# Two transformer blocks on one core: x turned in two halves around the next chunk, and one post norm in another order

## The chip, the cores and the metric

The kernel runs on one core of a Trainium2 chip. The metric is the device time of one execution in microseconds (us). TensorE multiplies matrices and turns tiles (a transpose is a product with the identity), VectorE and ScalarE work on rows and evict PSUM, GpSimd casts and presets, and SyncE issues the loads.

## The reference, cut to what matters

Two blocks run one after the other on x, 256 rows of 2048, all in float32. Each has a mixer (the first: latent attention beside gated linear attention; the second: two kinds of attention beside a convolution, with 16 meta rows put ahead of x) and a gated feed-forward layer. Around each stands the same pattern:

```
h = rms_norm(x, g_pre) [* (1 + scale) + shift]     # first block only: modulation from c
o = mixer_or_ffn(h)                                # begins with h @ w
x = x + [gate *] rms_norm(o, g_post)
```

So between the last product of one stage and the first of the next lie a post norm (a row's mean square over 2048 columns, then the residual sum), a pre norm of the new x, and the transposition of h, since the next product contracts over the 2048 columns.

## The kernel before, in words

**Products.** A float32 product is done as three: weights and x are each split in a rounded part and a rest (`whi`, `wlo`, `xh`, `xl`), and `xh*whi + xl*whi + xh*wlo` is summed in PSUM. Weights arrive in units of 128 x 2048 numbers (1 MB) in a ring of four buffers (`raw`). A unit has two halves; `split_hi` (L430, ScalarE) rounds a half into `whi`, `split_lo` (L442, VectorE) takes the rest into `wlo`; there are four slots of each, so four halves can be split ahead. The semaphore `used` counts halves that TensorE is done with, `raw_done` halves that are split, `hi_ready` halves that are rounded.

**Chunks.** `chunk` (L527) computes four (in one place three) tiles of output over all 16 tiles k of x. It has eight parts h, each with one weight half and two tiles k (24 or 18 products, L541 to L543). With `x_split` given, parts 0, 2, 4 and 6 wait until four more tiles of x are split. The function takes one call `behind`, made after one part. `pe_ffn` (L992) runs chunks of the feed-forward layer in pairs (gate, up) in a loop, then the slabs of the down projection (L554).

**The gap between two stages.** The change touches three: the first between the first mixer's output projection and the first feed-forward layer (n = 1), the second between that layer and the second block's first projection (n = 2, with 16 meta rows as a third row block), the third between the second mixer and its feed-forward layer (n = 3, with two meta rows). In each:
- VectorE multiplies the two row blocks of o by the gain (`dve_gained`, L1569), then does the post norm (`dve_post`, L1576) and writes x. ScalarE takes the mean squares (`act_row_stats`, L630 the square with its row sum, L631 the root).
- ScalarE takes x's own mean squares (`act_norm_stats`), VectorE writes the normed rows (`dve_normed_row`, L656).
- TensorE turns the normed rows (`pe_turn_rows`, L671) into PSUM, tile k into bank k mod 8: first eight tiles row block by row block, then tile by tile as banks come free. When twelve tiles are evicted (banks 0 to 3 free again), it goes on to the chunk, which writes banks 0 to 3.
- ScalarE evicts the sixteen tiles one after the other into `xf` (`act_turned`, L683), and only then goes on to the splits of the next halves (h = 4 and up, `act_pairs` or a plain loop; in the feed-forward layers a loop is entered there).
- VectorE splits x in four groups of four tiles (`dve_split_x`, L693 and L694), in two gaps with the first four weight halves' rests between the groups, and only then goes on to `split_lo` of half 4.

In the first gap the output projection ends with `last_slabs` (L582): all slabs of row block 0, then all of row block 1, so that VectorE can begin with row block 0 (`rows_done`) while TensorE is at row block 1. VectorE multiplies both row blocks by the gain first, and does both post norms after that. ScalarE squares row block 0, splits two weight halves, squares row block 1, splits two more, and then takes x's two mean squares.

Every engine runs its instructions in the order in which they are written; semaphores order the engines among each other. No planner is involved.

Of the kernel before, what the change touches and what calls it, by code (L numbers as in the profile page):

```python
# [259 lines left out]
def two_blocks_kernel(nc, a, out):  # L260
# [266 lines left out]
    def chunk(u, w, b0, c0, c1, at=in_row, n0=0, nf=4, width=CW, i=0, nu=0, x_split=None,  # L527
              behind=None):


        for h in range(8):
            s = (w + h) % SLOTS
            pe.wait_ge(raw_done, 2 * (u + at(n0 + h // 2)) + h % 2 + 1 + i * (2 * nu))
            if x_split is not None and h % 2 == 0:
                pe.wait_ge(sem("x_split"), x_split + h // 2 + 1)
            for kk in range(2):
                k = 2 * h + kk
                for f in range(nf):
                    o = pb[:, b0 + f, 0:c1 - c0]
                    t = slice(kk * width + f * P, kk * width + (f + 1) * P)  # L540
                    mm(o, whi[:, s, t], xh[:, k, c0:c1], start=(k == 0), stop=False)  # L541
                    mm(o, whi[:, s, t], xl[:, k, c0:c1], start=False, stop=False)  # L542
                    last = mm(o, wlo[:, s, t], xh[:, k, c0:c1], start=False, stop=(k == KT - 1))  # L543
            last.then_inc(used, 1)
            if behind is not None and h == behind[0]:
                behind[1]()

# [85 lines left out]

    def act_norm_stats(n, ready):
        rows = [(t, row[2]) for t, row in enumerate(pre_rows(n))]
        if n > 1:
            rows = rows[1:] + rows[:1] * (n - 2)
        act_row_stats(n, rows, ready)

# [12 lines left out]
    def dve_normed_row(n, t):  # L652
# [3 lines left out]
        dve.tensor_scalar(to, src, rstd[0:r, n, t:t + 1], None, ALU.mult).then_inc(sem("normed"), 1)  # L656

    def pe_turn_rows(n):

        rows = pre_rows(n)  # L660
        rows = rows[1:] + rows[:1] if n == 3 else rows

        order = [(k, j) for j in range(len(rows)) for k in range(8)]
        order += [(k, j) for k in range(8, KT) for j in range(len(rows))]
        for k, j in order:
            if k == 0:
                pe.wait_ge(sem("normed"), NORMED_AT[n] + j + 1)
            if k > 7 and j == 0:
                pe.wait_ge(sem("turned_out"), KT * n + k - 7)
            r, c, _, src = rows[j]  # L670
            turn = pt(pb[:, k % 8, c:c + r], src[:, k * P:(k + 1) * P], kc[0:r, K_ID:K_ID + r])  # L671
            if j == len(rows) - 1:
                turn.then_inc(sem("turned"), 1)

        pe.wait_ge(sem("turned_out"), KT * n + (12 if n else KT))

    def act_turned(n, width, scale=None, shift=None):

        for k in range(KT):
            act.wait_ge(sem("turned"), KT * n + k + 1)  # L680
            sc = 1.0 if scale is None else scale(k)
            bi = 0.0 if shift is None else shift(k)
            act.activation(xf[:, k, 0:width], pb[:, k % 8, 0:width], ACT.Identity, scale=sc, bias=bi)\  # L683
               .then_inc(sem("turned_out"), 1)
# [307 lines left out]
    def pe_ffn(b, u, w, st, ada_rows=None):  # L992
# [5 lines left out]
        for g, n in enumerate(GROUPS):  # L998
            if g:
                pe.wait_ge(sem("part_done"), 4 * (2 * b + g) - 2)  # L1000

            def pair(i, u=u, w=w, c=c, gated=gated, at=in_row, nu=8):
                pe.wait_ge(*gated(i))
                chunk(u, w, 0, *gate_cols, at, 0, i=i, nu=nu, x_split=None if g else 8 * b)
                pe.wait_ge(sem("h_done"), c + i)
# [4 lines left out]
            if b == 0 and g == 1:  # L1010
# [5 lines left out]
                ada_rows(gateF, 0)  # L1016
                pe.wait_ge(sem("gate_out"), 1)
            else:
                with pe.Fori(0, n) as i:
# [927 lines left out]
    def _(_pe):  # L1947
# [43 lines left out]

        chunk(U_WIN2X, W_WIN2X, 0, 0, T2, nf=3, width=3 * P, x_split=4)
        with pe.Fori(0, 5) as i:
# [7 lines left out]
        for c in range(4):  # L2001
            at_least(pe, sem("oT_out"), c - 1)
            chunk(U_WOUT2 + 4 * c, W_WOUT2 + 8 * c, 4 * (c % 2), 0, NQ, behind=None if c else (FH // 2 - 1, pe_turn_yd))
        for k in range(KT):
# [17 lines left out]
    def _(_act):  # L2022
# [98 lines left out]
        for h in range(4, 8):  # L2121
            split_hi(U_WOUT + 2 * (h // 2), W_WOUT + h, h % 2, 3, 8, 8)
        act_row_stats(4, [(0, pb[:, 0:4, :])], lambda t: (sem("o_taken"), POST_AT[4] + 1))
        first_hi(U_FFN, W_FFN, hs=(0, 1))
        act_row_stats(4, [(1, pb[:, 4:8, :])], lambda t: (sem("o_taken"), POST_AT[4] + 2))
        first_hi(U_FFN, W_FFN, hs=(2, 3))
        act_norm_stats(1, lambda t: (sem("post4"), t + 1))
        act.wait_ge(raw_done, 2 * U_FFN)
# [52 lines left out]
    def _(_dve):  # L2181
# [66 lines left out]
        for t in range(NT):  # L2248
            dve.wait_ge(*((used, W_FFN) if t else (sem("rows_done"), 1)))
            dve_gained(4, pb[:, 4 * t:4 * t + 4, :], by_bank(adaA[:, :]), by_bank(xs[:, t, :]))  # L2250
        for t in range(NT):
            dve_post(4, t, xs[:, t, :], x[:, t, :], (sem("o_taken"), POST_AT[4] + t + 1), t + 1)
# [16 lines left out]
        post_ffn(5)  # L2269
        for t in range(3):  # L2270
            dve_normed_row(2, t)
# [82 lines left out]
```

## Time and profile before

| | |
|---|---|
| time, median of 3 runs | 2489.42 us (2488.79 to 2492.36) |
| the profiled execution's own time | 2487.22 us |
| its span, first to last instruction | 2485.2 us |
| TensorE busy | 2329.9 us, 94% of the span |
| VectorE, ScalarE, GpSimd busy | 1536.9, 1086.1 and 117.4 us |
| mean granted TensorE clock | 0.968 of full speed |

All times in the rows are microseconds from the start of the span. A row of the timeline has the start, the time taken, engine, line, operation, output<-inputs with shapes, and a count; the bracket is the engine's idle time before it and what ended that.

### The profile page before, as it was taken

Reading aid. Unit: us, or ns where it says so; the run is one execution under the profiler, and the core shown is the slowest. Engines: PE = TensorE matmul, PEld = TensorE weight load, DVE = VectorE, ACT = ScalarE, POOL = GpSimd, SP = SyncE. Lnnn points to the kernel's source line nnn. Section 1 sums busy time; section 2 is a strip of 40 time slices with the busy share of each in tenths; the row PEclk is TensorE's granted clock in tenths of the full one; section 3 lists DMA queues with packets and bytes.
Section 4 is the critical chain, followed back from the end, with each engine's and each line's share of the span. In section 5 each row is a group of like instructions: output and inputs, shape, how many; then the busy total and the mean of one; then the engine's idle time right before and its main releaser. Section 6 shows DMA issues by size and latency. Waiting matters only on the chain.

```text
span 2485.2 us, 41767 instructions
## 1 busy us (share of the span) xinstructions
PE 2329.9 (94%) x16338; PEld 2169.7 (87%) x16338; DVE 1536.9 (62%) x1724; ACT 1086.1 (44%) x1255; POOL 117.4 (5%) x246
## 2 busy tenths in 40 slices
PE   3999879799999999999899998997999999999997
PEld 3899658799998899988699995797999988999976
DVE  7988788655554477644644994446655644566545
ACT  5463343544434344443544335345444433344433
POOL 0000012000001100001100000000000011000010
PEclk9999989899999999999899997698999999999999
DMA  9988659555555578845464551153555555555552
GB/s 396 421 327 324 250 193 388 180 187 186 185 186 190 198 256 288 283 163 193 137 189 154 195 175 34 52 187 108 181 185 181 177 184 195 186 177 185 186 184 104
DMA packets 162949, 506.35 MB, mean 204 GB/s; under 512 B 8110, under 2 KB 12494, under 8 KB 134046
## 3 DMA queue, kind: packets, MB, share of 16 engines
q1 hardware_dynamic: 161536, 500.28, 57.3%
q0 software_dynamic: 752, 3.47, 0.5%
q10 hardware_dynamic: 576, 1.44, 0.2%
q8 instruction: 57, 0.93, 0.1%
q14 instruction: 28, 0.23, 0.0%
HBM read 503.06 MB, written 2.10 MB: 203 GB/s over the span
## 4 chain that ended last, share of the span: by engine, by line
PE 85%; DVE 6%; DMA 4%; ACT 3%; issue 2%; SPq 0%; ACTq 0%; DVEq 0%
PE pb L554 22%; PE pb L541 18%; PE pb L543 18%; PE pb L542 18%; DMA raw<-w_in 3%; DVE raw L453 1%; PE pb L520 1%; PE pb L521 1%; PE pb L522 1%; PE pb L671 1%; DVE wlo L483 1%; DVE x L1576 1%; DMA raw<-w_ada 1%; DVE wlo L442 1%; PE pb L1060 1%
## 5 line engine op out<-in xcount | busy, mean ns | idle before, releaser
L442 DVE TENSOR_TENSOR wlo<-raw,whi 128x1024 fp32r<-128x1024 f32 (+1 forms) x716 | 866.3, 1220 | 768.3 <-ACT whi L430 768.1
L430 ACT ACTIVATE whi<-raw 128x1024 fp32r<-128x1024 f32 (+1 forms) x716 | 748.3, 1054 | 1086.7 <-PE pb L543 711.2
L541 PE MATMUL pb<-xh,whi 128*128 128x256 f32 (+2 forms) x3760 | 1067.0, 284 | 6.1 <-DVE xl L1767 2.5
L543 PE MATMUL pb<-xh,wlo 128*128 128x256 f32 (+2 forms) x3760 | 1066.0, 284 | 0.0
L542 PE MATMUL pb<-xl,whi 128*128 128x256 f32 (+2 forms) x3760 | 1065.9, 283 | 0.0
L541 PEld LDWEIGHTS pb<-xh,whi 128*128 128x128 f32 x3760 | 712.5, 189 | 7.5 <-DVE xl L1767 2.8
L542 PEld LDWEIGHTS pb<-xl,whi 128*128 128x128 f32 x3760 | 713.9, 190 | 0.0
L543 PEld LDWEIGHTS pb<-xh,wlo 128*128 128x128 f32 x3760 | 712.5, 189 | 0.0
L554 PE MATMUL pb<-whi,stg 128*128 128x512 f32 x1664 | 449.2, 391 | 24.4 <-DVE wlo L442 16.3
L554 PEld LDWEIGHTS pb<-whi,stg 128*128 128x128 f32 x1664 | 313.3, 189 | 92.6 <-issue 17.5
L554 PE MATMUL pb<-wlo,stg 128*128 128x512 f32 x832 | 257.3, 391 | 0.0
L554 PEld LDWEIGHTS pb<-wlo,stg 128*128 128x128 f32 x832 | 156.9, 189 | 32.8
L453 DVE CUSTOM_DVE_ANT_0 raw<-raw,gateF,bcol 128x2048 f32<-128x2048 f32 x47 | 111.3, 2384 | 6.3 <-DMA raw<-w_ada 5.9
L602 POOL CAST stg<-hTh 128x256 fp32r x88 | 35.7, 406 | 1453.5 <-PE pb L543 1065.6
L492 PE MATMUL pb<-xh,whi 128*128 128x256 f32 (+1 forms) x256 | 73.3, 286 | 14.9 <-DVE wlo L483 8.5
L671 PE MATMUL pb<-kc,xs 128*128 128x128 f32 x128 | 28.2, 382 | 56.9 <-ACT xs L2038 31.8
L2301 DVE SCALAR_TENSOR_TENSOR zT<-upad,colv,zT x180 | 75.5, 478 | 0.0
L671 PEld LDWEIGHTS pb<-kc,xs 128*128 128x128 f32 x128 | 22.2, 201 | 59.0 <-issue 54.1
L493 PE MATMUL pb<-xl,whi 128*128 128x256 f32 (+1 forms) x256 | 72.5, 283 | 0.0
L494 PE MATMUL pb<-xh,wlo 128*128 128x256 f32 (+1 forms) x256 | 72.4, 283 | 0.0
L520 PE MATMUL pb<-xh,whi 128*128 128x256 f32 x240 | 68.5, 286 | 4.1 <-DVE wlo L442 4.1
L521 PE MATMUL pb<-xl,whi 128*128 128x256 f32 x240 | 68.0, 283 | 0.0
(368 smaller groups left out, 1733.5 us busy)
## 6 DMA issues: line engine op xcount, KB each, us to landing
raw<-w_ada SPq DMA_DIRECT2D x79, 1024.0 KB, 6.6
raw<-w_ffn_gate SPq DMA_DIRECT2D x44, 1024.0 KB, 5.2
raw<-w_ffn_up SPq DMA_DIRECT2D x44, 1024.0 KB, 5.2
raw<-w_ffn_down SPq DMA_DIRECT2D x44, 1024.0 KB, 4.8
raw<-w_gate SPq DMA_DIRECT2D x44, 1024.0 KB, 5.1
raw<-w_up SPq DMA_DIRECT2D x44, 1024.0 KB, 5.1
raw<-w_down SPq DMA_DIRECT2D x44, 1024.0 KB, 4.7
raw<-w_in SPq DMA_DIRECT2D x40, 1024.0 KB, 5.0
```

The source lines that it names most:

```text
L430: act.activation(to, src, ACT.Copy).then_inc(hi_ready, 1)
L442: dve.tensor_tensor(to, src, hi, ALU.subtract).then_inc(raw_done, 1)
L453: return dve.tensor_tensor_reduce(unit, unit, csb[:, :], g, b, ALU.mult, ALU.add, to)
L492: mm(o, whi[:, s, wt], xh[:, k, 0:SEQ], start=(k == 0 and n % 2 == 0), stop=False, skip_group_check=True)
L520: mm(o, whi[:, s, t], xh[:, k, 0:SEQ], start=(k == 0 and f % 2 == 0), stop=False, skip_group_check=True)
L521: mm(o, whi[:, s, t], xl[:, k, 0:SEQ], start=False, stop=False, skip_group_check=True)
L541: mm(o, whi[:, s, t], xh[:, k, c0:c1], start=(k == 0), stop=False)
L542: mm(o, whi[:, s, t], xl[:, k, c0:c1], start=False, stop=False)
L543: last = mm(o, wlo[:, s, t], xh[:, k, c0:c1], start=False, stop=(k == KT - 1))
L554: last = mm(pb[:, 4 * t + 2 * hh + c, :], stg[:, s, part, t * P:(t + 1) * P], wt[:, ws, c * CW:(c + 1) * CW], start=first and part == 0 an ...
L671: turn = pt(pb[:, k % 8, c:c + r], src[:, k * P:(k + 1) * P], kc[0:r, K_ID:K_ID + r])
L2301: op = dve.scalar_tensor_tensor(acc, src, wt, acc, ALU.mult, ALU.add)
```

## The change

- `chunk` takes a table of calls, one for each part named in it (`behind[h]`), in place of one call.
- `pe_turn_rows(n)` for n > 0 turns eight tiles only and waits for all eight to be evicted; they lie in banks 4 to 7 and 0 to 3 (`turn_bank`). `pe_turn_more(n)` gives two calls for the next chunk: after part 1 tiles 8 to 11 are turned, after part 3 tiles 12 to 15 (once tiles 8 to 11 are evicted), all in banks 4 to 7.
- In the feed-forward layers the loop's first pair is written out ahead of the loop, with these calls in its gate chunk.
- In the first gap VectorE does row block 0's gain and post norm, then row block 1's. Row block 1's gain waits for ScalarE's statistics of row block 1, and these wait for TensorE's last slab and no longer for the gain. A square root of a zeroed column is put ahead of ScalarE's statistics. ScalarE's splits of the first four weight halves move: two between x's two mean squares, two behind them.
- In the second gap the normed rows are written and turned in the order row block 0, meta rows, row block 1.

`act_turned` reads the new banks; the order of ScalarE's evictions and splits, and of VectorE's, is otherwise as it was.

```diff
@@ chunk
-            if behind is not None and h == behind[0]:
-                behind[1]()
+            if behind is not None and h in behind:
+                behind[h]()
@@ act_norm_stats
-    def act_norm_stats(n, ready):
+    def act_norm_stats(n, ready, behind_first=lambda: None):
...
-        act_row_stats(n, rows, ready)
+        act_row_stats(n, rows[:1], ready)
+        behind_first()
+        act_row_stats(n, rows[1:], ready)
+    def turn_bank(n, k):
+        if n == 0:
+            return k % 8
+        return 4 + k if k < 4 else k - 4 if k < 8 else 4 + k % 4
+    def turn_rows_of(n):
+        rows = pre_rows(n)
+        return rows if n < 2 else rows[1:] + rows[:1] if n == 3 else [rows[1], rows[0], rows[2]]
+    def turn(n, k, row, last):
+        r, c, _, src = row
+        p = pt(pb[:, turn_bank(n, k), c:c + r], src[:, k * P:(k + 1) * P], kc[0:r, K_ID:K_ID + r])
+        if last:
+            p.then_inc(sem("turned"), 1)
     def pe_turn_rows(n):
...
+        rows = turn_rows_of(n)
+        for j, row in enumerate(rows):
+            pe.wait_ge(sem("normed"), NORMED_AT[n] + j + 1)
+            for k in range(8):
+                turn(n, k, row, j == len(rows) - 1)
+        if n == 0:
...
+        else:
+            pe.wait_ge(sem("turned_out"), KT * n + 8)
+    def pe_turn_more(n):
+        def four(k0, ready):
+            pe.wait_ge(sem("turned_out"), KT * n + ready)
+            rows = turn_rows_of(n)
+            for k in range(k0, k0 + 4):
+                for j, row in enumerate(rows):
+                    turn(n, k, row, j == len(rows) - 1)
+        return {1: lambda: four(8, 4), 3: lambda: four(12, 12)}
@@ pe_ffn
+            elif g == 0:
+                pair(0, behind=pe_turn_more(2 * b + 1))
+                with pe.Fori(1, n) as i:
+                    pair(i)
@@ TensorE, second gap
-        chunk(U_WIN2X, W_WIN2X, 0, 0, T2, nf=3, width=3 * P, x_split=4)
+        chunk(U_WIN2X, W_WIN2X, 0, 0, T2, nf=3, width=3 * P, x_split=4, behind=pe_turn_more(2))
@@ ScalarE, first gap
-        act_row_stats(4, [(0, pb[:, 0:4, :])], lambda t: (sem("o_taken"), POST_AT[4] + 1))
-        first_hi(U_FFN, W_FFN, hs=(0, 1))
-        act_row_stats(4, [(1, pb[:, 4:8, :])], lambda t: (sem("o_taken"), POST_AT[4] + 2))
+        act.activation(stat[:, 4, 3:4], stat[:, 4, 3:4], ACT.Sqrt, bias=eps)
+        act_row_stats(4, [(t, pb[:, 4 * t:4 * t + 4, :]) for t in range(NT)],
+                      lambda t: ((used, W_FFN) if t else (sem("o_taken"), POST_AT[4] + 1)))
+        act_norm_stats(1, lambda t: (sem("post4"), t + 1), lambda: first_hi(U_FFN, W_FFN, hs=(0, 1)))
         first_hi(U_FFN, W_FFN, hs=(2, 3))
-        act_norm_stats(1, lambda t: (sem("post4"), t + 1))
         act.wait_ge(raw_done, 2 * U_FFN)
         act_turned(1, SEQ, lambda k: mods[:, 3, k:k + 1], lambda k: mods[:, 2, k:k + 1])
@@ VectorE, first gap
         for t in range(NT):
-            dve.wait_ge(*((used, W_FFN) if t else (sem("rows_done"), 1)))
+            dve.wait_ge(*((sem("rms"), RMS_AT[4] + 2) if t else (sem("rows_done"), 1)))
             dve_gained(4, pb[:, 4 * t:4 * t + 4, :], by_bank(adaA[:, :]), by_bank(xs[:, t, :]))
-        for t in range(NT):
             dve_post(4, t, xs[:, t, :], x[:, t, :], (sem("o_taken"), POST_AT[4] + t + 1), t + 1)
@@ VectorE, second gap
-        for t in range(3):
+        for t in (1, 0, 2):
             dve_normed_row(2, t)
```

## Rows read from the trace of the kernel before

**Rows 1.** The page's part 4, the chain that ended last, shares of the span.

```profile
PE 85%; DVE 6%; DMA 4%; ACT 3%; issue 2%; SPq 0%; ACTq 0%; DVEq 0%
```

**Rows 2.** Waits of the whole run: engine, line, releaser, us, times, longest.

```profile
ACT whi L430 <- PE pb L543: 711.2, 414, 4.1
...
PE pb L671 <- DVE xs L656: 25.0, 3, 14.2
...
PE pb L671 <- DVE xms L656: 11.3, 1, 11.3
```

**Rows 3.** Timeline of ScalarE, first gap.

```profile
446.71 1.88 ACT L630 ACTIVATE xf<-pb 128x2048 f32<-128x2048 f32 x1 [6.42 <-DVE xs L1569]
...
448.70 1.28 ACT L631 ACT_TABLE_LOAD   x1
449.99 0.29 ACT L631 ACTIVATE stat<-stat,epsc 128x1 f32<-128x1 f32 x1
...
462.93 7.41 ACT L683 ACTIVATE xf<-pb,mods 128x256 f32<-128x256 f32 x16 [2.15 <-PE pb L671]
470.35 1.28 ACT L430 ACT_TABLE_LOAD   x1
473.68 1.06 ACT L430 ACTIVATE whi<-raw 128x1024 fp32r<-128x1024 f32 x1 [2.04 <-PE pb L543]
```

**Rows 4.** Timeline of VectorE, first gap.

```profile
449.82 2.29 DVE L1569 TENSOR_TENSOR xs<-pb,adaA 128x2048 f32<-128x2048 f32 x1 [3.15 <-PE pb L554]
...
454.81 2.35 DVE L1576 SCALAR_TENSOR_TENSOR x<-xs,rstd,x 128x2048 f32<-128x2048 f32 x1
...
461.01 1.29 DVE L656 TENSOR_SCALAR xs<-x,rstd 128x2048 f32<-128x2048 f32 x1
...
464.89 0.69 DVE L693 CAST xh<-xf 128x1024 fp32r<-128x1024 f32 x1 [0.33 <-ACT xf L683]
465.62 1.23 DVE L694 TENSOR_TENSOR xl<-xf,xh 128x1024 fp32r<-128x1024 f32 x1
```

**Rows 5.** Timeline of TensorE, first gap.

```profile
460.29 6.89 PE L671 MATMUL pb<-kc,xs 128*128 128x128 f32 x32 [10.51 <-DVE xs L656]
469.04 0.36 PE L541 MATMUL pb<-xh,whi 128*128 128x256 f32 x1 [1.86 <-ACT xf L683]
```

**Rows 6.** Timeline of ScalarE, second gap.

```profile
1229.83 6.17 ACT L683 ACTIVATE xf<-pb,colv 128x272 f32<-128x272 f32 x16 [2.80 <-PE pb L671]
```

**Rows 7.** Timeline of VectorE, second gap.

```profile
1228.86 1.82 DVE L442 TENSOR_TENSOR wlo<-raw,whi 128x768 fp32r<-128x768 f32 x2
1231.49 0.73 DVE L693 CAST xh<-xf 128x1088 fp32r<-128x1088 f32 x1 [0.80 <-ACT xf L683]
1232.25 1.29 DVE L694 TENSOR_TENSOR xl<-xf,xh 128x1088 fp32r<-128x1088 f32 x1
```

**Rows 8.** Timeline of TensorE, second gap.

```profile
1235.03 0.37 PE L541 MATMUL pb<-xh,whi 128*128 128x272 f32 x1
```

**Rows 9.** Timeline of VectorE, third gap.

```profile
1714.14 1.23 DVE L694 TENSOR_TENSOR xl<-xf,xh 128x1032 fp32r<-128x1032 f32 x1
```

**Rows 10.** Timeline of TensorE, third gap.

```profile
1716.75 0.36 PE L541 MATMUL pb<-xh,whi 128*128 128x258 f32 x1 [0.20 <-ACT xf L683]
```

**Rows 11.** Busy by stretch, turns alone: length, PE, PEld, granted clock, DMA, GB/s.

```profile
466.05:466.60 0.55, 0.55 (x6) 0.47 (x5) 1.00 0.73 164
```

**Rows 12.** Timeline of ScalarE, third gap.

```profile
1711.79 5.98 ACT L683 ACTIVATE xf<-pb,colv 128x258 f32<-128x258 f32 x16 [3.18 <-PE pb L671]
1717.79 1.28 ACT L430 ACT_TABLE_LOAD   x1
```

**Rows 13.** Busy by stretch: length, PE, PEld, DVE, ACT, POOL, granted clock, DMA, GB/s.

```profile
467.20:469.00 1.80, 0.00 (x0) 0.00 (x0) 1.80 (x2) 1.80 (x5) 0.00 (x0) 1.00 1.00 387
469.50:472.80 3.30, 3.30 (x18) 3.30 (x17) 3.23 (x5) 2.12 (x3) 0.00 (x0) 0.50 0.76 210
472.90:476.20 3.30, 3.30 (x30) 3.30 (x30) 3.00 (x3) 1.06 (x1) 0.00 (x0) 1.00 0.25 95
```

More of the change, by code:

```diff
@@ L656, in dve_normed_row @@
         dve.tensor_scalar(to, src, rstd[0:r, n, t:t + 1], None, ALU.mult).then_inc(sem("normed"), 1)
-    def pe_turn_rows(n):
[L660 to L675, printed above, removed]
+    def turn_bank(n, k):
[10 more added lines that the diff above has]
+            p.then_inc(sem("turned"), 1)
+    def pe_turn_rows(n):
+        rows = turn_rows_of(n)
[4 more added lines that the diff above has]
+        if n == 0:
+            for k in range(8, KT):
+                pe.wait_ge(sem("turned_out"), k - 7)
+                for j, row in enumerate(rows):
+                    turn(n, k, row, j == len(rows) - 1)
+            pe.wait_ge(sem("turned_out"), KT)
+        else:
[5 more added lines that the diff above has]
+            for k in range(k0, k0 + 4):
+                for j, row in enumerate(rows):
+                    turn(n, k, row, j == len(rows) - 1)
+        return {1: lambda: four(8, 4), 3: lambda: four(12, 12)}
     def act_turned(n, width, scale=None, shift=None):
@@ L682, in act_turned @@
             bi = 0.0 if shift is None else shift(k)
-            act.activation(xf[:, k, 0:width], pb[:, k % 8, 0:width], ACT.Identity, scale=sc, bias=bi)\
+            act.activation(xf[:, k, 0:width], pb[:, turn_bank(n, k), 0:width], ACT.Identity, scale=sc, bias=bi)\
                .then_inc(sem("turned_out"), 1)
@@ L1000, in pe_ffn, with pair @@
                 pe.wait_ge(sem("part_done"), 4 * (2 * b + g) - 2)
-            def pair(i, u=u, w=w, c=c, gated=gated, at=in_row, nu=8):
+            def pair(i, u=u, w=w, c=c, gated=gated, at=in_row, nu=8, behind=None):
                 pe.wait_ge(*gated(i))
-                chunk(u, w, 0, *gate_cols, at, 0, i=i, nu=nu, x_split=None if g else 8 * b)
+                chunk(u, w, 0, *gate_cols, at, 0, i=i, nu=nu, x_split=None if g else 8 * b,
+                      behind=behind)
                 pe.wait_ge(sem("h_done"), c + i)
@@ L2002, in _ @@
             at_least(pe, sem("oT_out"), c - 1)
-            chunk(U_WOUT2 + 4 * c, W_WOUT2 + 8 * c, 4 * (c % 2), 0, NQ, behind=None if c else (FH // 2 - 1, pe_turn_yd))
+            chunk(U_WOUT2 + 4 * c, W_WOUT2 + 8 * c, 4 * (c % 2), 0, NQ, behind=None if c else {FH // 2 - 1: pe_turn_yd})
         for k in range(KT):
```

## The prediction

> **What bounds the kernel now.** I read the chain of waits on the page first: TensorE holds 85% of it [rows 1]. The whole run's waits come next: ScalarE, which rounds each weight half before VectorE takes the rest, waits for TensorE 414 times, 711.2 us, while TensorE waits long in few places only, among them at the first turn of a stage (L671): 25.0 us in three waits, the longest 14.2, and one of 11.3 [rows 2]. Those are the gaps between blocks where x is normed, turned, evicted and split again; the change works on all three. Everything behind a gap is paced by TensorE, so what counts is when the first product (L541) starts and how many microseconds TensorE is held up within the chunk that follows. A chunk has eight parts (h 0 to 7), and four weight halves are split ahead of it; part 4 is the first that needs a new split.
>
> **Part 1: row 0's post norm early (first gap only).** Today ScalarE loads the square-root table after its first square, 1.28 us [rows 3]; the added square root of a zeroed column pulls that load into the wait before it, 6.42 us long [rows 3]. So row 0's statistics end at about 449.0 and VectorE's post norm of row 0 runs 449.2 to 451.6, beside row 1's last slab. But row 1's multiplication by the gain now waits for ScalarE's square of row 1 (1.88, 0.11 to its sum and 0.29 for the root, [rows 3]): it moves from 449.82 [rows 4] to 452.2, so row 1's post norm, behind that 2.29, a reciprocal and its own 2.35, ends at 456.95, against 457.16 today (454.81 + 2.35, [rows 4]). The gain there is 0.2. ScalarE's order buys more: only one pair of splits (2 x 1.06, [rows 3]) stands before x's row-1 square, which starts at 457.0; its root ends at 459.3 and the normed row 1 starts at 459.55 instead of 461.01 [rows 4].
>
> **Part 2: the chunk starts after eight tiles.** Each start waits for the eighth eviction and for the first split of x (a cast and a subtraction on VectorE).
> - First gap: turns of row 1 from 460.9 at 0.21 each (32 in 6.89, [rows 5]); ScalarE, free of its last splits at 461.2, evicts from 461.45, 7.41/16 = 0.46 apart [rows 3], and ends the eighth at 465.2. The split of the first four tiles waits for the fourth eviction (463.4) and ends at 465.4 (0.69 + 1.23 and the step between, [rows 4]). First product at 465.6, today 469.04 [rows 5]: 3.4 earlier.
> - Second gap: the new order (row 0, meta, row 1) brings the first eviction from 1229.83 [rows 6] to 1229.5, since row 1 is normed last either way. Fourth eviction 1231.1, then cast and subtraction, 0.73 + 1.29 [rows 7]: first product 1233.3 for 1235.03 [rows 8], 1.7 earlier.
> - Third gap: nothing ahead of the turns changes. The first split of x ends at 1714.14 + 1.23 = 1715.4 [rows 9], first product 1715.5 for 1716.75 [rows 10], 1.25 earlier.
> Sum: 6.35 us won.
>
> **Part 3: what the moved turns cost.** Today they lie in the wait for evictions. Moved, they stand in TensorE's own queue between products, where nothing hides them. A turn takes about 0.11 at the full clock (6 counted in 0.55, [rows 11]) and 0.21 at half. Four tiles are 8 turns in the first gap, 0.95 with a hand-over; with the third, narrow row 1.2 in each of the others. After part 1 that is all there is to pay: 3.35.
>
> After part 3 there is more. ScalarE's program still has all sixteen evictions in one piece ahead of the split for part 4, and VectorE's has all four splits of x ahead of it. Today the last eviction ends near 470.3 and ScalarE then waits 2.04 for TensorE to free a slot [rows 3], so the order is free. After the change tiles 12 to 15 are turned only when part 3 is done, so the last eviction, the last split of x and part 4's weights all queue behind that, with TensorE idle. Counted from the end of part 3:
> - First gap: first of the four tiles turned and its eviction begun at +0.45; the fourth ends at +2.4 (three steps of 0.46, and some 0.6 for one). Then the table load that stands between the evictions and L430's copy, 1.28, and the copy, 1.06 [rows 3]: +4.8. VectorE is done with the last split of x at +4.4 (cast and subtraction), then takes 1.23 for the rest of the weights, a subtraction as wide as x's [rows 4]: +6.1. Part 4 starts 6.15 late.
> - Second gap: fourth eviction ends at +2.2 (steps of 6.17/16, [rows 6]); no table load; the copy is done at +3.1, but VectorE does the last split of x first (some 1.95 for 0.73 and 1.29 pipelined) and then half a split pair, 1.82/2 [rows 7]: 5.2 late.
> - Third gap: as the first with evictions 5.98/16 apart and the same table load [rows 12]: 5.85 late.
> Sum 17.2, of which the turns are 3.35. With the first group of turns (3.35) TensorE is held 20.55 and starts 6.35 earlier: 14.2 us lost. Bounds for the second hold-ups: at least the turns (3.35) if the weights were ready, at most 17.2 plus a microsecond each for queueing; I take 17.2, every link being a row. Queued behind: loads into the ring's third and fourth buffers go out some 8 to 10 us later in the first gap. Their data is next wanted at part 12, more than 15 us after part 4 restarts, since a part is 24 products, 2.6 at 30 in 3.30 [rows 13], so I price it at 0; peeling the loop's first pass is 0 too, as its register instructions run ahead of the products (bounds -0.4 to +0.5 each, about the 0.5 that lies between the twelfth eviction's end and 469.04).
>
> **The clock.** TensorE's granted clock fell to half between 469.5 and 472.8, after it had stood without work from 467.2 to 469.0 [rows 13]. Equal stretches hold 18 products at half and 30 at full [rows 13]: such a fall costs 3.3 x 12/30 = 1.3 to 1.4 us. The first gap pays one today and will again. In the second and third gaps TensorE goes straight from turns to products today; the change opens an idle 2.5 and 3.4 us ahead of the first product, so I add one fall in each, and one behind each of the three second hold-ups (3.9 to 5.2 us idle): 5 x 1.4 = 7.0. Bounds 0 and 8 falls, 11.2.
> The Trainium skill (TensorE: Matmul & The Clock Gate, "What's actually happening") gives the slow level as the one an idle engine falls back to. If only a stretch with no work at all counted, none of the five would be sure and the sum would be 14.2 alone; the trace's fall behind the 1.8 us gap speaks against that reading.
> The Trainium skill (ScalarE: Activation LUTs, "Table sets: the hidden batching unit") has copies and identities in every table set and a load only before an activation that needs one. By that, no load would stand before L430's copy and the sum would be 2 x 1.28 less; here one does, at 470.35 and 1717.79, as a loop is entered.
>
> **Sum.** 14.2 + 7.0 = 21.2. The profiled execution took 2487.22 (span 2485.2): 2508.4. The median of the runs shown is 2.2 above it, so on that scale 2510.
>
> **The rivals.**
> - Two falls of the clock behind each second hold-up instead of one: 3 x 1.4 more, 2514.8. For it: TensorE does little for some 5 us, then restarts. Against: the fall behind 467.2 to 469.0 lasted one short stretch only.
> - No falls of the clock: 2489.4 + 14.2 = 2503.6. For it: turns keep TensorE partly busy. Against: the row at 469.5.
> - Not slower: the weights of part 4 come in time, so that the second hold-up is the turns alone. Mechanism: ScalarE gets to L430 before its last four evictions, or those come early enough. Then 2 x 3.35 - 6.35 = +0.35, with the two early falls +3.15: 2490 to 2492.6. It decides when the last eviction ends some 3.7 us ahead of part 3's end. For it: splits wait about 2 us in every part today. Against: program order, since the last turns come after part 3 on TensorE itself.
> - Faster: as before, and turning eight tiles lets the clock recover before the first products in the first gap, and the early falls don't come: 0.35 - 1.4 and up to 4 us from evictions that overlap better than I laid them out, about 2484. Nothing in the rows carries the 4 us.
> - The change does less than it says: row 0's post norm beside the slabs buys only 0.2 on VectorE (Part 1), because row 1's gain now waits for ScalarE. That is in the sum; if the whole first start gain fell away it would be 3.4 more.
>
> **How the numbers follow.** Forecast 0.62, two falls 0.10, no falls 0.14, not slower 0.09, faster 0.05. The likeliest case's own range is 2503 to 2516. The range over cases, 2500 to 2518, leaves out the last two and allows 3 us on either side for start gains and hand-overs. About 0.2%, 5 us, is what a measurement can tell: slower 0.62 + 0.10 + 0.14 = 0.86, same 0.09, faster 0.05.
>
> **What would show it.** TensorE's waits should list three new ones, 3.9 to 5.2 us, released by VectorE's L442 at part 4 of the first chunk behind each gap. First products should stand 3.4, 1.7 and 1.25 closer to the end of the slabs or turns before. ScalarE's sixteen evictions should come as eight, four and four. Half clock should show behind the second and third gap's first products. The forecast is wrong if part 4 starts within 2 us of the last turns, or if L430's copy for it runs before the last eviction.

## The result, and the profile after

The changed kernel takes 2515.68 us (median of 4 runs, 2513.41 to 2522.33), the kernel before beside it 2489.11; the ratio is 1.0107 with an interval of 1.0091 to 1.0123, that is 26.6 us slower (22.7 to 30.6). Forecast was 2510, 21.2 slower, in a range of 2500 to 2518. The profiled execution took 2513.41, its span 2511.4, which is 26.2 above the span before; the mean granted clock is 0.962.

The page's part 4 and one row of part 5, after, and that row before:

```profile
PE 82%; DVE 8%; DMA 5%; ACT 3%; issue 2%; ACTq 0%; DVEq 0%; SPq 0%
...
L541 PE MATMUL pb<-xh,whi 128*128 128x256 f32 (+2 forms) x3760 | 1072.3, 285 | 25.4 <-DVE wlo L442 13.5
```

```profile
L541 PE MATMUL pb<-xh,whi 128*128 128x256 f32 (+2 forms) x3760 | 1067.0, 284 | 6.1 <-DVE xl L1767 2.5
```

Against [rows 1] TensorE's share of the chain fell by three points and VectorE's rose by two: TensorE is waiting for VectorE where it did not. TensorE now stands idle 25.4 us ahead of products of L541 for 6.1 before, 13.5 of it for L442. TensorE's waits say where (engine, line, releaser, us, times, longest; three stretches, 440 to 500, 1205 to 1275 and 1690 to 1780):

```profile
PE pb L541 <- DVE wlo L442: 5.0, 1, 5.0
PE pb L541 <- DVE xl L725: 2.9, 1, 2.9
...
PE pb L541 <- DVE wlo L442: 3.5, 1, 3.5
PE pb L541 <- DVE xl L725: 2.4, 1, 2.4
...
PE pb L541 <- DVE wlo L442: 4.2, 1, 4.2
PE pb L541 <- DVE xl L725: 3.3, 1, 3.3
```

In each gap there is one wait for x's first split (L725, once L694) at the first product, and one new one for weights. TensorE's timeline has both in their places; the bracket is the idle time and its end:

```profile
464.50 0.37 PE L541 MATMUL pb<-xh,whi 128*128 128x256 f32 x1 [2.87 <-DVE xl L725]
...
471.75 1.03 PE L675 MATMUL pb<-kc,xs 128*128 128x128 f32 x8
...
478.29 1.04 PE L675 MATMUL pb<-kc,xs 128*128 128x128 f32 x8
484.32 0.58 PE L541 MATMUL pb<-xh,whi 128*128 128x256 f32 x1 [4.99 <-DVE wlo L442]
...
1239.28 0.56 PE L541 MATMUL pb<-xh,whi 128*128 128x272 f32 x1 [2.40 <-DVE xl L725]
...
1257.97 0.60 PE L541 MATMUL pb<-xh,whi 128*128 128x272 f32 x1 [3.54 <-DVE wlo L442]
...
1721.22 3.39 PE L675 MATMUL pb<-kc,xs 128*128 128x128 f32 x16 [14.17 <-DVE xs L658]
...
1728.53 0.55 PE L541 MATMUL pb<-xh,whi 128*128 128x258 f32 x1 [3.33 <-DVE xl L725]
...
1751.21 0.58 PE L541 MATMUL pb<-xh,whi 128*128 128x258 f32 x1 [4.19 <-DVE wlo L442]
```

The reader sees the turns (L675, once L671) in two groups between products in the first gap, and directly behind the second group the wait. What TensorE waits for stands in ScalarE's timeline, first, second and third gap:

```profile
460.43 3.75 ACT L714 ACTIVATE xf<-pb,mods 128x256 f32<-128x256 f32 x8 [0.25 <-PE pb L675]
472.17 1.93 ACT L714 ACTIVATE xf<-pb,mods 128x256 f32<-128x256 f32 x4 [7.98 <-PE pb L675]
478.71 1.93 ACT L714 ACTIVATE xf<-pb,mods 128x256 f32<-128x256 f32 x4 [4.61 <-PE pb L675]
480.65 1.28 ACT L430 ACT_TABLE_LOAD   x1
481.95 3.90 ACT L430 ACTIVATE whi<-raw 128x1024 fp32r<-128x1024 f32 x4
...
1252.88 2.08 ACT L714 ACTIVATE xf<-pb,colv 128x272 f32<-128x272 f32 x4 [4.57 <-PE pb L675]
1254.86 3.03 ACT L430 ACTIVATE whi<-raw 128x768 fp32r<-128x768 f32 x4
...
1745.49 2.04 ACT L714 ACTIVATE xf<-pb,colv 128x258 f32<-128x258 f32 x4 [5.86 <-PE pb L675]
1747.55 1.28 ACT L430 ACT_TABLE_LOAD   x1
1748.84 3.90 ACT L430 ACTIVATE whi<-raw 128x1024 fp32r<-128x1024 f32 x4
```

The sixteen evictions of [rows 3] in one group (7.41) have become eight, four and four. ScalarE stands idle 7.98 and 4.61 us between them, since program order keeps it from the splits of L430; then it does four splits in a row, late. VectorE does the same with its split of x and L442, here in the first gap, after the post norms of part 1 of the change:

```profile
448.39 2.35 DVE L1612 SCALAR_TENSOR_TENSOR x<-xs,rstd,x 128x2048 f32<-128x2048 f32 x1
451.18 2.29 DVE L1605 TENSOR_TENSOR xs<-pb,adaA 128x2048 f32<-128x2048 f32 x1 [0.44 <-ACT stat L631]
...
453.57 2.35 DVE L1612 SCALAR_TENSOR_TENSOR x<-xs,rstd,x 128x2048 f32<-128x2048 f32 x1
...
458.52 1.28 DVE L658 TENSOR_SCALAR xs<-x,rstd 128x2048 f32<-128x2048 f32 x1
...
481.40 1.23 DVE L725 TENSOR_TENSOR xl<-xf,xh 128x1024 fp32r<-128x1024 f32 x1
483.04 4.63 DVE L442 TENSOR_TENSOR wlo<-raw,whi 128x1024 fp32r<-128x1024 f32 x4 [0.41 <-ACT whi L430]
```

Row 0's post norm starts as the last slab does (448.35) and is beside it for 0.4 of its 2.35 us. Row 1's gain waits 0.44 for ScalarE, so row 1's post norm ends 7.57 behind the start of the last slab, 7.76 before: the 0.2 of the prediction. The normed row 1 starts at 458.52 for 461.01 [rows 4], 1.4 us earlier when counted from the last slab, which is itself 1.05 earlier in this trace. The clock by stretch (length, PE, PEld, DVE, ACT, POOL, granted clock, DMA, GB/s):

```profile
481.00:484.20 3.20, 0.00 (x0) 0.00 (x0) 2.75 (x4) 3.19 (x4) 0.00 (x0) 0.62 0.00 0
484.40:487.70 3.30, 3.30 (x16) 3.30 (x17) 3.27 (x3) 1.45 (x2) 0.00 (x0) 0.50 0.28 59
488.80:492.10 3.30, 3.30 (x31) 3.30 (x30) 1.23 (x1) 1.06 (x1) 0.00 (x0) 1.00 1.03 390
...
1258.10:1261.40 3.30, 3.30 (x15) 3.30 (x16) 2.42 (x3) 0.00 (x0) 3.30 (x6) 0.50 0.45 20
```

With TensorE empty from 481.0 to 484.2 the granted clock falls; the first 3.3 us of products behind the wait hold 16 products at half, where the same length holds 31 at full.

### The profile page after: what moved, and what is told of

Same layout as the page of the kernel before. It is cut to its first block, busy times and chain, and to the rows that moved or that the text cites. A ratio compares the mean times of both kernels' runs of the same rounds, so it can differ in the third digit from the quotient of the medians.

```text
span 2511.4 us, 41733 instructions
## 1 busy us (share of the span) xinstructions
PE 2340.3 (93%) x16338; PEld 2179.9 (87%) x16338; DVE 1536.4 (61%) x1724; ACT 1087.1 (43%) x1256; POOL 124.5 (5%) x246
## 3 DMA queue, kind: packets, MB, share of 16 engines
q8 instruction: 63, 1.03, 0.2%
## 4 chain that ended last, share of the span: by engine, by line
PE 82%; DVE 8%; DMA 5%; ACT 3%; issue 2%; ACTq 0%; DVEq 0%; SPq 0%
PE pb L554 19%; PE pb L541 18%; PE pb L543 18%; PE pb L542 18%; DMA raw<-w_in 3%; DMA raw<-w_out 2%; DVE wlo L442 1%; DVE raw L453 1%; PE pb L520 1%; PE pb L522 1%; PE pb L521 1%; PE pb L675 1%; DVE x L1612 1%; DMA sigc<-w_ada 1%; ACT whi L430 1%
## 5 line engine op out<-in xcount | busy, mean ns | idle before, releaser
L442 DVE TENSOR_TENSOR wlo<-raw,whi 128x1024 fp32r<-128x1024 f32 (+1 forms) x716 | 865.3, 1220 | 764.1 <-ACT whi L430 764.0
L430 ACT ACTIVATE whi<-raw 128x1024 fp32r<-128x1024 f32 (+1 forms) x716 | 747.4, 1053 | 1075.1 <-PE pb L543 698.3
L541 PE MATMUL pb<-xh,whi 128*128 128x256 f32 (+2 forms) x3760 | 1072.3, 285 | 25.4 <-DVE wlo L442 13.5
L541 PEld LDWEIGHTS pb<-xh,whi 128*128 128x128 f32 x3760 | 718.0, 191 | 27.6 <-DVE wlo L442 14.6
L675 PE MATMUL pb<-kc,xs 128*128 128x128 f32 x128 | 27.1, 363 | 66.5 <-DVE xs L658 34.7
L675 PEld LDWEIGHTS pb<-kc,xs 128*128 128x128 f32 x128 | 20.9, 190 | 68.6 <-issue 64.2
```

What stands on the lines that cost most here:

```text
L430: act.activation(to, src, ACT.Copy).then_inc(hi_ready, 1)
L442: dve.tensor_tensor(to, src, hi, ALU.subtract).then_inc(raw_done, 1)
L675: p = pt(pb[:, turn_bank(n, k), c:c + r], src[:, k * P:(k + 1) * P], kc[0:r, K_ID:K_ID + r])
```

## How the times of the gaps are compared

For every kernel below I took from its trace the time from the last slab before a gap (in the third gap: from the first turn) to the first product of part 7 of the chunk behind it. Before it is 41.03, 36.25 and 29.09 us. The table has the differences from that, their sum, and beside it what the timing says, (ratio - 1) x 2489. Each row's gaps come from one execution, and so do those of before; e12 below moves one gap by 2.1 us at unchanged code, so a difference of that size in one gap is not told apart from chance.

| kernel | gap 1 | gap 2 | gap 3 | sum | timed, with interval |
|---|---|---|---|---|---|
| changed | +5.4 | +10.7 | +11.3 | +27.4 | +26.6 (22.7 to 30.6) |
| turns after parts 0 and 1 (e1) | -1.8 | +4.7 | +5.3 | +8.2 | +4.2 (1.7 to 6.5) |
| turns after parts 1 and 2 (e2) | +2.2 | +6.0 | +6.7 | +14.9 | +16.4 (12.7 to 20.2) |
| two splits before the last evictions (e3) | -1.0 | +4.7 | +4.4 | +8.1 | +8.0 (5.0 to 10.7) |
| norms' order alone (e4) | -3.1 | +0.3 | +2.2 | -0.6 | -2.0 (-4.2 to 0.2) |
| e1, row block by row block (e5) | -1.8 | +3.0 | +3.1 | +4.3 | +3.5 (1.0 to 6.2) |
| changed, TensorE kept busy in gap 2 (e6) | +5.1 | +9.0 | +11.3 | +25.3 | +30.6 (26.6 to 34.8) |
| twelve tiles ahead (e7) | -2.7 | +3.2 | +2.3 | +2.8 | +4.5 (1.5 to 7.5) |
| the same, by row block (e8) | -2.6 | +2.4 | +2.4 | +2.1 | -1.0 (-4.2 to 2.2) |
| old norms, turns moved (e9) | +8.3 | +10.8 | +11.2 | +30.4 | +30.4 (26.6 to 34.1) |
| sixteen ahead in gap 1 (e10) | -4.9 | +0.5 | +2.2 | -2.1 | -5.0 (-7.7 to -2.2) |
| e10 with twelve ahead in gaps 2 and 3 (e11) | -4.9 | +1.8 | +2.6 | -0.4 | +1.5 (-0.7 to 3.7) |
| before, a second profile (e12) | -0.2 | -0.1 | +2.1 | +1.9 | one run each |

The sums follow the timing within 5.3 us, most within 3, so the three gaps hold nearly all of what the change does.

## The experiments

**e1, turns after parts 0 and 1.** My theory: the loss is the second hold-up, since the last turns are late and the splits for part 4 are queued behind their evictions on ScalarE and VectorE. The rival: it is made elsewhere, as by the loads going out later, so that moving the turns by two parts wouldn't matter.

```diff
-        return {1: lambda: four(8, 4), 3: lambda: four(12, 12)}
+        return {0: lambda: four(8, 4), 1: lambda: four(12, 12)}
```

> The changed kernel, with tiles 8 to 11 turned after part 0 and tiles 12 to 15 after part 1 of the next chunk (in place of parts 1 and 3). As many turns on TensorE as in the changed kernel. Theory 1 (part 4's weights come late, since ScalarE and VectorE have the last evictions and the last split of x ahead of them in program order): the last eviction begins two parts earlier (4.5 to 5.8 us), more than the three waits of 5.0, 3.5 and 4.2 us, so these waits go (-12.7) and the falls of the clock behind them too (three times about 2.2): 2515.7 - 19 = about 2496.5. Theory 2 (turns between products cost, by their own time and by the clock): as many turns, so 2515.7 within 2 us.

2494.12 against 2490.09 for before beside it, ratio 1.0017 (1.0007 to 1.0026). Its TensorE waits between 440 and 500 have no L442:

```profile
...
PE pb L541 <- DVE xl L725: 2.7, 1, 2.7
```

Two parts earlier and 22 of the 26.6 us are gone. The theory holds, the rival falls.

**e2, turns after parts 1 and 2.** The same edit with parts 1 and 2: the hold-up should shrink with the time that the turns are early.

> The changed kernel, with tiles 12 to 15 turned after part 2 in place of part 3 (tiles 8 to 11 after part 1 as before). Theory 1: each of the three waits at part 4 shrinks by one part (2.8, 2.3 and 2.9 us), to about 2.2, 1.2 and 1.3 us: -8.0, and some of the falls of the clock behind them go (0 to 6 us): 2502 to 2508. Theory 2: 2515.7 within 2 us.

2505.72, ratio 1.0066 (1.0051 to 1.0081), between e1 and the change. The wait for L442 is still there and shorter, 2.19 us in the first gap; 1.3 and 1.1 in the others:

```profile
482.81 0.39 PE L541 MATMUL pb<-xh,whi 128*128 128x256 f32 x1 [2.19 <-DVE wlo L442]
```

**e3, two splits before the last evictions.** The turns stay after parts 1 and 3; ScalarE and VectorE split halves 4 and 5 before they take tiles 12 to 15. This takes away the queue and leaves the late turns. Of the edit, ScalarE's part in the feed-forward layers (`rest` evicts tiles 12 to 15):

```diff
-        def body(i, at, nxt, within=None):
-            halves(4, 9, i, at)
+        def body(i, at, nxt, within=None, rest=None):
+            halves(4, 6, i, at)
+            if rest is not None:
+                rest()
+            halves(6, 9, i, at)
...
+        if rest is not None:
+            body(a0, at, lambda: halves(16, 20, a0, at), rest=rest)
+            a0 += 1
         with act.Fori(a0, a1 - 1) as i:
...
```

> The changed kernel with its turns where they are (after parts 1 and 3), but ScalarE and VectorE split the weights of parts 4 and 5 ahead of the last four evictions and the last split of x (for that the first pass of their loops in the feed-forward layers is written out). Theory 1: the three waits at part 4 (5.0, 3.5, 4.2 us) go with the falls behind them: about 2496, as with the earlier turns. Theory 2: only the order on ScalarE and VectorE changes, so 2515.7 within 2 us.

2496.8, ratio 1.0032 (1.002 to 1.0043). Its ScalarE timeline in the first gap:

```profile
473.44 1.93 ACT L714 ACTIVATE xf<-pb,mods 128x256 f32<-128x256 f32 x4 [8.69 <-PE pb L675]
475.25 2.02 ACT L430 ACTIVATE whi<-raw 128x1024 fp32r<-128x1024 f32 x2
479.97 1.93 ACT L714 ACTIVATE xf<-pb,mods 128x256 f32<-128x256 f32 x4 [2.70 <-PE pb L675]
481.78 2.96 ACT L430 ACTIVATE whi<-raw 128x1024 fp32r<-128x1024 f32 x3
```

The splits stand in the idle time ahead of 479.97, and TensorE has no wait for L442 in any of the three gaps. So it isn't the late turns that cost, but what was written behind them on two other engines: some 19 of 26.6 us.

**e4 and e9, the two halves of the change apart.** e4 is the kernel before with the first gap's new order of norms alone; e9 is the changed kernel without it. ScalarE's part of e9's edit:

```diff
-        act.activation(stat[:, 4, 3:4], stat[:, 4, 3:4], ACT.Sqrt, bias=eps)
-        act_row_stats(4, [(t, pb[:, 4 * t:4 * t + 4, :]) for t in range(NT)],
-                      lambda t: ((used, W_FFN) if t else (sem("o_taken"), POST_AT[4] + 1)))
-        act_norm_stats(1, lambda t: (sem("post4"), t + 1), lambda: first_hi(U_FFN, W_FFN, hs=(0, 1)))
+        act_row_stats(4, [(0, pb[:, 0:4, :])], lambda t: (sem("o_taken"), POST_AT[4] + 1))
+        first_hi(U_FFN, W_FFN, hs=(0, 1))
+        act_row_stats(4, [(1, pb[:, 4:8, :])], lambda t: (sem("o_taken"), POST_AT[4] + 2))
         first_hi(U_FFN, W_FFN, hs=(2, 3))
+        act_norm_stats(1, lambda t: (sem("post4"), t + 1))
...
```

> The kernel before with the first gap's new order of gains, post norms, statistics and weight splits alone; turns and chunk starts as before. Theory 1: first eviction about 1.5 us earlier (one pair of weight splits less ahead of x's second mean square), nothing else: 2489.1 - 1.5 = 2487.6. Rival: the new wait of row block 1's gain for ScalarE's statistics costs what the early post norm wins, or more: 2489 to 2491.

> The changed kernel with the order of the norms before both the first and the second gap as it was; only the turns are moved. Theory 1 (the norms' new order in the first gap is worth the 1.5 us by which its first product came earlier in the kernel with that order alone, and adds to the rest): 1 to 2 us above the changed kernel, about 27 to 29 us above the kernel before. Rival (the early post norm itself holds something up once the turns are moved): below the changed kernel, 24 us or less above the kernel before.

(The expectation of e9 names the second gap's order too; in the kernel that ran, that order stayed as in the change.) e4: 2488.38, ratio 0.9992 (0.9983 to 1.0001). In its trace the first product stands 18.10 behind the last slab for 19.64, and part 1 follows 2.91 later for 4.44 at half clock before: 3.1 us in the gap, of which the timing resolves none for sure. e9: 2519.51, ratio 1.0122 (1.0107 to 1.0137). Its first product stands 17.72 behind the last slab, 16.14 in the change, and the gap is 2.9 longer. The traces agree that the norms' order gains 1.5 at the start, or 3 with the clock, and adds to the rest; whether the clock's part belongs to that order or to the one execution is not shown. The intervals of e9 and the change overlap, so the timing alone does not show the gain.

**e5, row block by row block.** In e1 each moved group turns tile by tile, a 128-row turn next to a 16-row one in the second gap. Here all four tiles of one row block come first:

```diff
-            for k in range(k0, k0 + 4):
-                for j, row in enumerate(rows):
+            for j, row in enumerate(rows):
+                for k in range(k0, k0 + 4):
```

> Tiles turned after parts 0 and 1 as in the first experiment (2494.1), but four tiles at a time row block by row block, so that the narrow block's turns follow each other, in place of tile by tile. Theory 3 (the changed kernel's extra over the forecast comes in part from turns that change between 128 rows and 16 or 2 rows: 12 take 2.05 us where 1.2 was forecast): 0.8 us less for each of four groups, 2490.9. Rival (the 2.05 us are the evictions' pace or the hand-over from products): unchanged, 2494.

2493.89 against 2491.58, ratio 1.0014 (1.0004 to 1.0025), where 2490.9 was expected: the timing can't tell e5 from e1 (1.0007 to 1.0026). The trace can. Second gap, turns alone (length, PE, PEld, clock, DMA, GB/s), first the changed kernel, then e5:

```profile
1245.40:1247.60 2.20, 2.09 (x12) 1.41 (x12) 1.00 0.05 17
1252.10:1254.20 2.10, 2.05 (x12) 1.31 (x12) 1.00 0.00 0
```

```profile
1237.50:1238.90 1.40, 1.35 (x12) 1.15 (x12) 1.00 1.02 382
1241.10:1242.60 1.50, 1.41 (x12) 1.18 (x12) 1.00 0.00 0
```

The same twelve turns at the same clock take 2.05 to 2.09 us mixed and 1.35 to 1.41 grouped. The second and third gaps in e5's trace are 1.7 and 2.2 us shorter than in e1's. In the first gap, where all turns have 128 rows, eight take 1.03 or 1.04 in either order, so it is not the order of tiles and banks that costs.

**e6, TensorE kept busy.** The changed kernel with 30 turns whose result nobody reads behind tiles 12 to 15 in the second gap, to fill the wait for L442.

```diff
+        def extra(f):
+            f()
+            if n == 2:
+                for _ in range(30):
+                    pt(pb[:, 3, 0:P], xs[:, 0, 0:P], ident)
+
-        return {1: lambda: four(8, 4), 3: lambda: four(12, 12)}
+        return {1: lambda: four(8, 4), 3: lambda: extra(lambda: four(12, 12))}
```

> The changed kernel, with 30 more turns of one tile into an unused bank behind tiles 12 to 15 in the second gap alone, so that TensorE works through most of its 3.5 us wait for part 4. The turns' result is not used. Theory 4 (the slow clock behind part 4 comes from TensorE's idle wait there): the wait for weights ends as before, but parts 4 and 5 run at the full clock: 2.3 us less, about 2513.4. Rival (the fall does not depend on the wait, or the extra turns delay part 4): 2515.7 or above.

2519.26, ratio 1.0123 (1.0107 to 1.014): not below the change as expected. The trace of its second gap:

```profile
1257.80:1261.30 3.50, 3.48 (x31) 3.24 (x31) 2.70 (x3) 3.46 (x6) 0.62 (x3) 1.00 0.00 0
1261.50:1264.80 3.30, 3.26 (x25) 3.26 (x26) 2.59 (x3) 0.62 (x1) 3.30 (x6) 1.00 0.36 12
```

The hold-up is as long as before (part 3 to part 4 8.08, 8.07 in the change), but the products behind it run at the full clock: parts 4 and 5 take 2.39 and 2.25 for 4.25 and 2.79, 2.4 us less. So in this execution the clock behind the hold-up stayed up when TensorE had turns to do, and 2.4 us is the price of its fall there. That the total didn't follow is open: 2.4 us lies within what the two intervals leave, and the profiled execution (2514.41) is the fastest of five.

**e7 and e8, twelve tiles ahead.** If eight tiles ahead cost a hold-up, twelve ahead and the last four after part 0 should keep the earlier start and pay nothing: TensorE turns tiles 8 to 11 before the chunk as banks come free, and still starts after eight evictions. e8 turns the last four row block by row block.

```diff
+            for k in range(8, 12):
+                pe.wait_ge(sem("turned_out"), KT * n + k - 7)
+                for j, row in enumerate(rows):
+                    turn(n, k, row, j == len(rows) - 1)
             pe.wait_ge(sem("turned_out"), KT * n + 8)
...
-        return {0: lambda: four(8, 4), 1: lambda: four(12, 12)}
+        return {0: lambda: four(12, 12)}
```

> Twelve tiles turned ahead of the chunk, tiles 8 to 11 while TensorE waits for the first split of x (each behind the eviction that frees its bank); the chunk still starts after eight evictions, and tiles 12 to 15 are turned after part 0. All else as in the changed kernel. Theory 1 with theory 4: no wait at part 4, half the turns between products (about 5.1 us less than the first experiment's 2494.1), and less idle ahead of the first products, so fewer falls of the clock there: 2485 to 2489, under the kernel before (2490.1). Rival (turning early delays the first evictions or the start): 2490 or above.

> The kernel with twelve tiles turned ahead, its last four turned row block by row block. Theory 3: 0.8 us less in two gaps, 1.6 under the kernel with twelve tiles: 2483.5 to 2487.5. Rival: equal to it.

e7: 2494.52, ratio 1.0018 (1.0006 to 1.003), a miss: 2485 to 2489 was expected. e8: 2487.85, ratio 0.9996 (0.9983 to 1.0009), no different from before; the two intervals overlap, and by the gaps in the traces e8 is 0.7 below e7, where 1.6 was expected. In e8's second gap:

```profile
1231.50:1234.80 3.30, 3.30 (x17) 3.30 (x16) 3.27 (x4) 0.49 (x1) 0.00 (x0) 0.50 0.71 204
1237.50:1240.80 3.30, 3.30 (x29) 3.30 (x28) 2.36 (x3) 2.46 (x5) 0.28 (x3) 1.00 0.00 0
```

The first product comes 0.9 earlier behind the slabs (19.48 for 20.39), but the first part runs at half clock and takes 5.55 for 2.34, with a group of turns in it of 1.3. What the start gains is paid back at once.

**e10 and e11, sixteen tiles ahead in the first gap.** There a turned tile is 256 columns wide, so two fit a bank: all sixteen are turned ahead, no turn stands between products, and the chunk starts after eight evictions. e10 has this with the norms' new order and leaves gaps 2 and 3 as before; e11 takes e8's way there.

```diff
+    def turn_at(n, k):
+        if n != 1:
+            return k % 8, 0
+        return (4 + k, 0) if k < 4 else (k - 4, 0) if k < 8 else (4 + k % 4, (k - 8) // 4 * SEQ)
...
-            if k > 7 and j == 0:
+            if k > 7 and j == 0 and (n != 1 or k < 12):
...
-        pe.wait_ge(sem("turned_out"), KT * n + (12 if n else KT))
+        pe.wait_ge(sem("turned_out"), KT * n + (8 if n == 1 else 12 if n else KT))
```

> The kernel before with the first gap's new order of norms and, in the first gap alone, all sixteen tiles turned ahead of the chunk, the last eight two to a bank, so that the chunk starts after eight evictions and no turn stands between its parts; the second and third gaps as before. Theory 1 (the second hold-ups came from the moved turns and nothing else): no wait behind the first parts, first product about 18.1 - 2 = 16 us behind the last slab, 2 us below the kernel before. Rival (what is won at the start is paid back by first parts at half clock, as with twelve tiles ahead): first product earlier but the first part 2 us longer, within 0.5 us of the kernel with the norms' order alone, that is 0 to 1 below the kernel before.

> As the kernel with sixteen tiles ahead in the first gap, and in the second and third gaps twelve tiles are turned ahead, the last four after part 0, each group of four row block by row block. Theory 1 (in those gaps the earlier start is eaten by first parts at half clock): equal to the kernel with sixteen tiles in the first gap alone or up to 2 us above it. Rival (the earlier starts of 1 to 1.5 us count in full): 2 to 3 us below that kernel.

e10: 2486.0 against 2489.24, ratio 0.998 (0.9969 to 0.9991), the only kernel here whose interval lies below before. It overlaps that of e4 (0.9983 to 1.0001), which has the norms' order alone, so the timing does not show what the sixteen tiles add; by the traces it is 1.8 us in this gap. Its first gap:

```profile
460.55 1.94 PE L680 MATMUL pb<-kc,xs 128*128 128x128 f32 x8 [8.85 <-DVE xs L658]
462.82 3.87 PE L680 MATMUL pb<-kc,xs 128*128 128x128 f32 x24 [0.33 <-DVE xs L658]
467.59 0.36 PE L541 MATMUL pb<-xh,whi 128*128 128x256 f32 x1 [0.90 <-DVE xl L704]
```

32 turns run through, TensorE idles 0.90 where it idled 1.86 [rows 5], and the first product stands 16.27 behind the last slab for 19.64. Its first part takes 2.93, all at full clock. e11: 2491.12, ratio 1.0006 (0.9997 to 1.0015), above e10: the rival, that earlier starts in gaps 2 and 3 count in full, falls there too. It is more above than the 0 to 2 us expected, 5.1 by the medians; its gaps in the trace hold 1.7 of that, and where the rest comes from is not shown.

**e12, the kernel before once more.** In the traces of e4 and e10 the third gap, whose code is that of before, is 2.2 us longer than before. Is that an effect of the edits?

> The kernel before, unchanged, profiled once more: which of TensorE's half-clock stretches belong to the code and which come and go between executions. Reading 1 (they come and go): at least one of these differs from the first profile of it: the half-clock stretch behind the first gap's first product (3.4 us, first part 4.44), none behind the third gap's first product (first part 2.93), one of some 6 us in the second mixer. The time between the gaps' starts then moves by 1 to 3.5 us for each. Reading 2 (they are set by the code alone): all three as before, and the third gap's first part at 4.7 in the kernels with the norms' order and with sixteen tiles ahead is an effect of what those kernels change.

The second profile (execution 2490.91, span 2488.9) answers it. Its third gap's first product stands at 1718.74, and behind it:

```profile
1718.80:1722.10 3.30, 3.30 (x16) 3.30 (x16) 3.23 (x4) 1.76 (x2) 0.00 (x0) 0.50 0.02 5
```

In the first profile of before 3.3 us at the same place hold 28 products at clock 1.00 and the first part takes 2.93; here it takes 4.61:

```profile
1716.80:1720.10 3.30, 3.30 (x28) 3.30 (x29) 3.23 (x5) 2.47 (x5) 0.00 (x0) 1.00 0.02 5
```

The half-clock stretches behind the first gap's first product and in the second mixer (1504.0 to 1510.8) came again. So one of the three comes and goes between executions of the same code. e4 and e10 have the third gap's half clock too, so three of the four executions of that code do, and the profile that all the differences here start from is the one without. In e12 no wait stood ahead of it: TensorE had turned from 1709.49 with no idle over 0.13 us when its turns slowed down, at 1715.5:

```profile
1715.01 0.44 PE L671 MATMUL pb<-kc,xs 128*128 128x128 f32 x2
...
1715.53 0.65 PE L671 MATMUL pb<-kc,xs 128*128 128x128 f32 x2
```

## Why the prediction was right, and where its sizes were off

The sign, the place and the mechanism came out as forecast; 2515.68 lies in the likeliest case's own range, 5.7 above the forecast of 2510 (the sum itself, 2489.42 and 21.2, makes 2510.6). Term by term, by the starts of the same products in both traces:

| term | forecast | measured |
|---|---|---|
| earlier first products | -3.4, -1.7, -1.25: -6.35 | -3.5, -1.5, -1.5: -6.5 |
| turns after part 1 | 0.95, 1.2, 1.2: +3.35 | 0.9, 2.1, 2.4: +5.4 |
| end of part 3 to part 4 | 6.15, 5.2, 5.85: +17.2 | 6.0, 5.8, 6.3: +18.2 |
| clock behind the hold-ups | 3 x 1.4: +4.2 | 2.0, 2.5, 1.8: +6.3 |
| clock behind the first products of gaps 2 and 3 | 2 x 1.4: +2.8 | 1.6, 2.4: +4.0 |
| sum | +21.2 | +27.4 |

- **The starts.** Right to 0.3 us in each gap, and for the reason given: in the first gap ScalarE evicts from 460.43 (I had 461.45), eight in 3.75, and the normed row 1 starts at 458.52 (I had 459.55). Both are a microsecond earlier than laid out because this trace's last slab is (448.35 for 449.40).
- **The hold-ups.** All three are there at part 4, released by L442, with pure waits of 5.0, 3.5 and 4.2 us (forecast 3.9 to 5.2 idle, so the second gap's is below it). The chain in the first gap is the one written down: last eviction ended at 480.64, table load 1.28, copy from 481.95, remainder from 483.04, product at 484.32. e3, which takes only the queueing away, and e1, which makes the last turns early, show it as the cause. The rival "not slower" had named the way out, ScalarE reaching L430 before its last four evictions; e3 is that kernel. It cost +8.0 and not the 0.35 to 3.15 of that rival, which had priced its turns at 6.7 us and the clock behind the first products at 2.8 at most: in e3's trace they took 10.3 and 4.0.
- **The turns.** The step that took 0.11 for each of twelve turns from the first gap's row [rows 11] (6 in 0.55, which is 0.09) failed for the other two: with a narrow row block among them twelve take 2.05. e5 shows why. In the trace of before the same mixed order runs at 0.53 for a tile of three turns; I had read that as the pace of evictions. Both groups of both gaps together are 3.4 us above their forecast, half of it in the table's row of turns and half in that of the hold-ups.
- **The clock.** The step that priced a fall at 1.4 us took the one short stretch behind 467.2 to 469.0 [rows 13] as the size of all. Behind the first hold-up half clock lasts from 481.8 to 488.6, 4.3 us of it with products: 16 for 31 in 3.3 us, 2.0 us lost. The rival of two falls (2.8 for each hold-up, 2514.8 in all) was nearer in time; each hold-up lost 1.8 to 2.5, between the two. The Trainium skill (TensorE: Matmul & The Clock Gate, "What's actually happening") has the slow level as that of an idle engine; the trace agrees, with all six restarts behind 2.4 to 5.0 us of idle at 0.50, and e6's second gap, where TensorE had work instead, at 1.00. e12's third gap does not: there the clock fell during the turns. Ahead of the second gap's first product the step was right in size for another reason. Nothing fell there: the granted clock is 0.50 from the first turn (1232.1) to 1242.7, through the 2.4 us of idle, where the kernel before was back at 1.00 from 1230.7, with 4.2 us of turns still to do. The case without falls is out.
- **An assumption that held for one execution only.** I wrote that in the third gap TensorE goes straight from turns to products at full clock. e12 shows that the kernel before has a fall there too in another execution. So the 2.4 us there are the change's only against the trace shown; a second profile of the kernel before would have told. The Trainium skill (TensorE: Matmul & The Clock Gate, "What's actually happening") says of a kernel's start that the number of slow products varies between runs of one kernel; here the same holds within a kernel, 2.93 and 4.61 us for the same part.
- **The table load.** It stands behind the last eviction in the first and third gap, 1.28 each, as priced. In e3, where the first pass is written out on ScalarE as well, splits follow evictions without one. The Trainium skill (ScalarE: Activation LUTs, "Table sets: the hidden batching unit") has copies and identities in every table set; e3's splits agree with that, while a load stands where a loop is entered in both traces.
- **What the terms leave out.** From the end of one gap to the start of the next the two traces differ by -1.05, +1.35, -3.1 and +1.6. Two further half-clock stretches (1109.8 to 1113.2, 2024.6 to 2028.0) cost 1.2 and 1.5. The -3.1 is one that went: the second mixer's products at 1505 ran at 0.50 before and at 1.00 after. Together -1.2, which joins the gaps' +27.4 to the spans' +26.2. Why those moved is not shown.

The loads that go out later and the written-out first pass, both priced at 0, left no wait of their own in TensorE's list for the three gaps.

## What to carry to other kernels

When work of one engine is moved into another stage, follow every engine that consumes it and ask what stands behind it in their programs: here two splits put ahead of the late evictions took back 19 of 27 us, with every turn left where it was. An earlier start is worth what its first microseconds run at; where the engine idled between turns and products, half clock took back 1.6 and 2.4 us in the changed kernel, while sixteen turned tiles without a break kept the full clock in the first gap of both traces that have them (first parts of 2.93 in e10 and 2.92 in e11). Profile the kernel before twice: what one execution has at half clock, the next may not.

## What the runs showed of the hardware that I had not expected

- Turns of 128 and of 16 rows in alternation cost more than the same turns in groups: twelve take 2.05 to 2.09 us against 1.35 to 1.41, at clock 1.00 both.
- A half-clock stretch came and went at unchanged code: the third gap's first part took 2.93 in one execution of the kernel before and 4.61 in another, and 4.67 and 4.71 in e4 and e10. In e12 it began while TensorE was turning tiles, with no idle over 0.13 us in the 6 us before.
- The 1.8 us idle in the first gap of the kernel before had a fall behind it [rows 13], and in e12 again; e4, with 1.77 us idle at the same place, had none, and its first part took 2.91 for 4.44.
